# The MLP's second product by a seven-product scheme in three quarters of the hidden units

### What is the reference?

```python
def first_block(...):
    ...
        h = h + cross_attention(rms_norm(h, g_cross[l]), rms_norm(mem, g_mem[l]), w_xq[l], w_xkv[l], w_xo[l])
        a = jnp.square(jax.nn.relu(rms_norm(h, g_mlp[l]) @ w_up[l]))   # w_up 1024 x 4096
        h = h + a @ w_down[l]                                          # w_down 4096 x 1024
    return rms_norm(h, g_final)
```

### Which lines change?

In the first three of the four groups, six groups of 512 hidden units take the place of three of 1024. The first product keeps its arithmetic (8 pieces of 8 chunks). For the second, the panels are taken in pairs (256 outputs), two halves of 256 hidden units and two halves of 512 tokens: a 2 x 2 block product, which Strassen's scheme does in seven products instead of eight. Per pair, GpSimd forms five sums of weight blocks (128 x 256 each) in `comb` and in place, and seven weight blocks are split in two slots instead of four blocks in one. Per group, VectorE forms ten sums of hidden blocks, and fourteen pieces of 128 x 512 are split instead of eight. Each of the 28 products (2 chunks, six matmuls) goes to one of eight banks, and VectorE adds or subtracts it into one or two halves of `h`: 48 such operations per group. Split panels have three places instead of two (the third in `pos_i` and the last chunk of `y`). The last quarter is computed as before.

The diff, cut to its core (the rest adapts counts of semaphores behind the MLP, `mlp_pe`, `mlp_act` and `mlp_dve` to the last quarter alone, and lets `comb` stand in for another buffer later):

```diff
         pos_i = sb("pos_i", [P, T], I32)
+        pos_r = nc.alloc_sbuf_tensor_at("pos_r", [P, T], R, offset=nc.sbuf_base - 4 * T)
         pos_f = pos_i[:, :].bitcast(F)
         arena_t, arena_rt = with_rounded("arena", [P, 17472])
         arena, arena_r = arena_t[:, :], arena_rt[:, :]
@@ -238,20 +239,14 @@
                 pool.wait_ge(S("weight_free"), m + CREDIT)
             split_panel(pool, m, 0, m, m % 2)

...
+        MLP_AT = UNIT_MAIN + 40
+        ST_GROUPS, ST_SLOTS = 6, 12
+        MORE = ST_GROUPS * (ST_SLOTS - 8)
+        MLP_RAW = UNIT_MAIN - KV_ELSEWHERE + 20
+        comb_t = sb("comb", [P, 6 * P])
+        comb = comb_t[:, :]
+        A11, A12, A21, A22 = (slice(2 * x * P, 2 * (x + 1) * P) for x in range(4))
+        SUM6, SUM1, SUM5 = (slice(2 * x * P, 2 * (x + 1) * P) for x in range(3))
+        ST_PLACE = [(w_hi[:, 0, :], w_lo[:, 0, :]), (w_hi[:, 1, :], w_lo[:, 1, :]), (pos_r[:, :], y_r[:, 7, :])]
+        ST_FORM = {"B11": 0, "E6": 1, "B22": 2, "E3": 3, "E1": 4, "E4": 5, "E7": 6, "B12": 7, "B21": 7}
+        ST_UP = [(0, 0), (1, 0), (0, 1), (1, 1), (2, 1), (3, 1), (2, 0), (3, 0)]
+        ST_SQUARE = [("B11", 0), ("B11", 1), ("B12", 0), ("B12", 1), ("B22", 0), ("B22", 1), ("B21", 0), ("B21", 1)]
+        ST_VALUE = [("B11", 0), ("B11", 1), ("B12", 0), ("E6", 0), ("B12", 1), ("E6", 1), ("B22", 0), ("E3", 0), ("E1", 0),
+                    ("B22", 1), ("E3", 1), ("E1", 1), ("B21", 0), ("E4", 0), ("E7", 0), ("B21", 1), ("E4", 1), ("E7", 1)]
+        ST_HIGH = [("B11", 0), ("B11", 1), ("E6", 0), ("E6", 1), ("B22", 0), ("E3", 0), ("E1", 0), ("B22", 1), ("E3", 1), ("E1", 1),
+                   ("E4", 0), ("E7", 0), ("E4", 1), ("E7", 1)]
+        ST_LOW = [("E6", 0), ("E6", 1), ("E3", 0), ("E3", 1), ("E1", 0), ("E1", 1), ("B11", 0), ("B22", 0), ("B11", 1), ("B22", 1),
+                  ("E4", 0), ("E7", 0), ("E4", 1), ("E7", 1)]
+        ST_PRODUCTS = [("E3", 0, 0), ("E6", 0, 2), ("E1", 0, 3), ("B11", 0, 1), ("B22", 1, 2), ("E4", 1, 1), ("E7", 1, 0)]
+        ST_ADDS = [(0, 1, 1, 1), (0, 0, 1, 1), (1, 1, 1, 1), (2, 0, 0, 1), (2, 1, 1, 1), (3, 1, 0, 1), (3, 1, 1, -1), (4, 0, 0, -1), (4, 0, 1, 1),
+                   (5, 0, 0, 1), (5, 1, 0, 1), (6, 0, 0, 1)]
+        def st_added(s, n):
+            return S("dn_evac"), 48 * s + (4 + 12 * (n // 7) + sum(a[0] <= n % 7 for a in ST_ADDS))
+        def columns_of(t, c):
+            return t.rearrange("p (o n) -> p o n", o=2)[:, :, 2 * c * P:2 * (c + 1) * P]
+        def as_two(t):
+            return t[:, 0:4 * P].rearrange("p (o n) -> p o n", o=2)
+        def st_value_at(s, f, x):
+            return S("hid_ready"), 18 * s + (ST_VALUE.index((f, x)) + 1)
+        def st_cols(x):
+            return slice(x * HALF, (x + 1) * HALF)
+        def st_pe(pe, s, first=False):
+            for q, (i, h) in enumerate(ST_UP):
+                if min(x for x in range(8) if ST_UP[x][0] == i) == q:
+                    panel_in(pe, ST_SLOTS * s + (MLP_AT + i))
+                if not first:
+                    pe.wait_ge(*st_added(s - 1, 20 + q))
+                elif q >= 4:
+                    pe.wait_ge(S("dn_evac"), q - 3)
+                hi, lo = ST_PLACE[i % 3]
+                for k in range(KC):
+                    if first and i < 2:
+                        pe.wait_ge(*split_ready("mlp", KC * h + k + 1))
+                    f, m = product(pe, bank((4 + q) % 8), (hi[:, k * P:(k + 1) * P], lo[:, k * P:(k + 1) * P]), u_mlp(k, h * HALF, (h + 1) * HALF),
+                                   k == 0, k == KC - 1)
+                    if k == 0 and frees(ST_UP, q):
+                        f.then_inc(S("weight_free"), 1)
+                m.then_inc(S("mlp_mm"), 1)
+                if first and q == 0:
+                    norm_pe(pe, "mlp", 1)
+            for n in range(28):
+                j, (form, slot, col) = n // 7, ST_PRODUCTS[n % 7]
+                if n % 7 in (0, 4):
+                    panel_in(pe, ST_SLOTS * s + (MLP_AT + 4 + 2 * j + slot))
+                if n < 8:
+                    pe.wait_ge(S("relu_done"), 8 * s + (n + 5 if n < 4 else n - 3))
+                else:
+                    pe.wait_ge(*st_added(s, n - 8))
+                hi, lo = ST_PLACE[(4 + 2 * j + slot) % 3]
+                for x in range(2):
+                    if j == 0:
+                        pe.wait_ge(S("hid_split"), 14 * s + (ST_LOW.index((form, x)) + 1))
+                    at = slice((2 * col + x) * P, (2 * col + x + 1) * P)
+                    f, m = product(pe, bank(n % 8), (hi[:, at], lo[:, at]),
+                                   (y_r[:, ST_FORM[form], st_cols(x)], hid_r[:, ST_FORM[form], st_cols(x)]), x == 0, x == 1)
+                    if n % 7 in (0, 4) and x == 0:
+                        f.then_inc(S("weight_free"), 1)
+                m.then_inc(S("mlp_mm"), 1)
+        def st_place_free(act, s, slot):
+            act.wait_ge(S("weight_free"), ST_SLOTS * s + (MLP_AT + slot - 1 + CREDIT))
+        def st_raw_in(e, s, x, came):
+            e.wait_ge(w_in[x], 64 * s + (16 * (MLP_RAW + came) + 16))
+        def st_act_up(act, s, i):
+            st_place_free(act, s, i)
+            st_raw_in(act, s, i % 2, i // 2)
+            high(act, ST_PLACE[i % 3][0], w_raw[:, i % 2, :]).then_inc(S("w_high"), 1)
+        def st_act_first(act, s, j):
+            st_place_free(act, s, 4 + 2 * j)
+            hi = ST_PLACE[(4 + 2 * j) % 3][0]
+            act.wait_ge(S("st_comb"), 20 * s + (5 * j + 5))
+            high(act, as_two(hi), columns_of(w_raw[:, j % 2, :], 0))
+            high(act, hi[:, 4 * P:8 * P], comb[:, 0:4 * P]).then_inc(S("w_high"), 1)
+        def st_act_second(act, s, j):
+            st_place_free(act, s, 5 + 2 * j)
+            hi = ST_PLACE[(5 + 2 * j) % 3][0]
+            high(act, as_two(hi), columns_of(w_raw[:, j % 2, :], 1))
+            high(act, hi[:, 4 * P:6 * P], comb[:, SUM5]).then_inc(S("w_high"), 1)
+        def st_act_high(act, s, f, x):
+            act.wait_ge(*st_value_at(s, f, x))
+            high(act, y_r[:, ST_FORM[f], st_cols(x)], hid[:, ST_FORM[f], st_cols(x)]).then_inc(S("hid_high"), 1)
+        def st_relu(act, s, q):
+            f, x = ST_SQUARE[q]
+            act.wait_ge(S("mlp_mm"), 36 * s + (q + 1))
+            act.activation(hid[:, ST_FORM[f], st_cols(x)], bank((4 + q) % 8), ACT.Relu).then_inc(S("relu_done"), 1)
+        def st_act(act, s):
+            st_act_up(act, s, 2)
+            for x in range(2):
+                st_relu(act, s, x)
+                st_act_high(act, s, "B11", x)
+            st_relu(act, s, 2)
+            st_act_high(act, s, "E6", 0)
+            st_act_up(act, s, 3)
+            st_relu(act, s, 3)
+            st_act_high(act, s, "E6", 1)
+            st_act_first(act, s, 0)
+            for x in range(2):
+                st_relu(act, s, 4 + x)
+                for f in ("B22", "E3", "E1"):
+                    st_act_high(act, s, f, x)
+            st_relu(act, s, 6)
+            st_act_high(act, s, "E4", 0)
+            st_act_high(act, s, "E7", 0)
+            st_act_second(act, s, 0)
+            st_relu(act, s, 7)
+            st_act_high(act, s, "E4", 1)
+            st_act_high(act, s, "E7", 1)
+            for j in range(1, 4):
+                st_act_first(act, s, j)
+                st_act_second(act, s, j)
+            for i in range(2):
+                st_act_up(act, s + 1, i)
+        def st_pool(pool, s):
+            for i in range(4):
+                pool.wait_ge(S("w_high"), ST_SLOTS * s + (MLP_AT + i + 1))
+                hi, lo = ST_PLACE[i % 3]
+                low(pool, lo, w_raw[:, i % 2, :], hi).then_inc(S("w_split"), 1)
+            for j in range(4):
+                raw = w_raw[:, j % 2, :]
+                pool.wait_ge(S("w_split"), ST_SLOTS * s + (MLP_AT + 4 + 2 * j + CREDIT))
+                st_raw_in(pool, s, j % 2, 2 + j // 2)
+                pool.tensor_tensor(comb[:, SUM6], raw[:, A21], raw[:, A11], ALU.subtract).then_inc(S("st_comb"), 1)
+                pool.tensor_tensor(comb[:, SUM1], raw[:, A11], raw[:, A22], ALU.add).then_inc(S("st_comb"), 1)
+                pool.tensor_tensor(comb[:, SUM5], raw[:, A11], raw[:, A12], ALU.add).then_inc(S("st_comb"), 1)
+                pool.wait_ge(S("st_comb"), 20 * s + (5 * j + 1))
+                pool.tensor_tensor(raw[:, A21], raw[:, A21], raw[:, A22], ALU.add).then_inc(S("st_comb"), 1)
+                pool.wait_ge(S("st_comb"), 20 * s + (5 * j + 3))
+                pool.tensor_tensor(raw[:, A12], raw[:, A12], raw[:, A22], ALU.subtract).then_inc(S("st_comb"), 1)
+                pool.wait_ge(S("w_high"), ST_SLOTS * s + (MLP_AT + 4 + 2 * j + 1))
+                hi, lo = ST_PLACE[(4 + 2 * j) % 3]
+                low(pool, as_two(lo), columns_of(raw, 0), as_two(hi))
+                low(pool, lo[:, 4 * P:8 * P], comb[:, 0:4 * P], hi[:, 4 * P:8 * P]).then_inc(S("w_split"), 1)
+                pool.wait_ge(S("w_high"), ST_SLOTS * s + (MLP_AT + 5 + 2 * j + 1))
```

(196 more changed lines are left out.)

7 lines of the change are left out of this document (4 added, 3 removed).

### Where does the old version spend its time?

How to read it: one execution, slowest core, us unless ns; L and a number is a source line. 1 busy time by engine, 2 the same in 40 slices (tenths; PEclk the granted TensorE clock), 3 DMA queues, 4 the chain that set the end, 5 groups by cost and what they waited for, 6 DMA issues and landing times.

```text
span 2372.6 us, 35603 instructions
## 1 busy us (share of the span) xinstructions
PE 2269.9 (96%) x14924; PEld 1789.4 (75%) x14924; DVE 1179.9 (50%) x1499; ACT 867.0 (37%) x1524; POOL 545.8 (23%) x244
## 2 busy tenths in 40 slices
PE   7999999998999999999999999999999999999997
PEld 4777766665787877778888888888676678778885
DVE  6776746767575554532122122123417476567654
ACT  4444457767444222231131131123325412354321
POOL 2322212121211222222222222122132033222221
PEclk9999999999999999999999999999999999999999
DMA  3211101113131000111111111112220011100022
GB/s 129 80 45 54 54 27 36 54 45 125 49 137 47 27 29 34 45 45 48 51 45 54 45 53 44 45 54 86 75 82 19 19 37 45 39 19 13 4 107 80
DMA packets 35487, 125.88 MB, mean 53 GB/s; under 512 B 3856, under 2 KB 4368, under 8 KB 34704
## 3 DMA queue, kind: packets, MB, share of 16 engines
q1 hardware_dynamic: 30864, 103.30, 13.4%
q10 hardware_dynamic: 4480, 20.49, 2.2%
HBM read 114.34 MB, written 8.91 MB: 52 GB/s over the span
## 4 chain that ended last, share of the span: by engine, by line
PE 83%; DVE 9%; ACT 5%; issue 2%; DMA 1%; ACTq 0%; POOL 0%; DVEq 0%
PE PS L183 22%; PE PS L185 21%; PE PS L184 21%; PE PS L2024 2%; PE PS L749 1%; PE PS L772 1%; PE PS L1197 1%; PE PS L934 1%; PE PS L899 1%; DVE arena L1018 1%; PE PS L916 1%; PE PS L317 1%; PE PS L1634 1%; DVE arena L398 1%; PE PS L1494 1%
## 5 line engine op out<-in xcount | busy, mean ns | idle before, releaser
L183 PE MATMUL PS<-u_r,w_hi 128*128 128x512 f32 x1280 | 517.7, 404 | 20.8 <-DVE y_r L193 7.3
L185 PE MATMUL PS<-u_r,w_lo 128*128 128x512 f32 x1280 | 500.6, 391 | 0.0
L193 POOL TENSOR_TENSOR w_lo<-w_raw,w_hi 128x1024 fp32r<-128x1024 f32 x143 | 363.5, 2542 | 576.9 <-ACT w_hi L189 570.9
L184 PE MATMUL PS<-arena_r,w_hi 128*128 128x512 f32 (+1 forms) x1152 | 434.6, 377 | 0.0
L232 POOL TENSOR_TENSOR w_hi<-w_raw,const 128x1024 fp32r<-128x1024 f32 x77 | 152.4, 1979 | 1139.5 <-PE PS L183 1069.1
L183 PEld LDWEIGHTS PS<-u_r,w_hi 128*128 128x128 f32 x1280 | 241.6, 189 | 82.2 <-DVE y_r L193 8.2
L185 PEld LDWEIGHTS PS<-u_r,w_lo 128*128 128x128 f32 x1280 | 241.3, 188 | 51.8
L184 PEld LDWEIGHTS PS<-arena_r,w_hi 128*128 128x128 f32 x1152 | 216.8, 188 | 40.1 <-issue 0.7
L183 PE MATMUL PS<-h_r,w_hi 128*128 128x512 f32 x512 | 209.4, 409 | 4.2 <-DVE u_r L406 3.7
L185 PE MATMUL PS<-h_r,w_lo 128*128 128x512 f32 x512 | 200.9, 392 | 0.0
L184 PE MATMUL PS<-y_r,w_hi 128*128 128x512 f32 x512 | 200.7, 392 | 0.0
(11 more groups left out here) (406 smaller groups left out, 3593.0 us busy)
## 6 DMA issues: line engine op xcount, KB each, us to landing
w_raw<-in_w SPq DMA_DIRECT2D x174, 512.0 KB, 3.5
arena<-in_w SPq DMA_DIRECT2D x10, 512.0 KB, 4.7
h<-in_xT ACTq DMA_DIRECT2D x1, 4096.0 KB, 14.4
u<-parked_stream ACTq DMA_DIRECT2D x1, 4096.0 KB, 12.5
out<-arena SPq DMA_DIRECT2D x16, 256.0 KB, 2.0
parked_stream<-h ACTq DMA_DIRECT2D x6, 512.0 KB, 2.6
h<-in_xT SPq DMA_DIRECT2D x8, 256.0 KB, 7.3
h<-in_xT ACTq DMA_DIRECT2D x8, 256.0 KB, 9.1
```

The costliest lines, as they stand in the source:

```text
L183: first = pe.matmul(out, a[0], b[0], start=start, stop=False)
L184: pe.matmul(out, a[0], b[1], start=False, stop=False)
L185: return first, pe.matmul(out, a[1], b[0], start=False, stop=stop)
L193: return e.tensor_tensor(out, x, hi_part.bitcast(F), ALU.subtract)
```

### How fast was the old version?

| what | before |
|---|---|
| time, median of three runs | 2368.17 us |
| the profiled execution's own time | 2374.37 us |
| span of its trace | 2372.6 us |
| granted TensorE clock, mean | 0.987 |
| TensorE busy (matmul) | 2269.9 us, 96% of the span |
| VectorE busy | 1179.9 us, 50% |
| ScalarE busy | 867.0 us, 37% |
| GpSimd busy | 545.8 us, 23% |
| TensorE's share of the chain that ended last | 83% |

### What happened to the run time?

Change in run time: +0.57%.

The kernel became slower: 2382.97 us (median of four, 2381.39 to 2384.87) against 2368.94 us for the kernel before beside it (2368.09 to 2370.13), a ratio of 1.0057 with a 95% interval of 1.0044 to 1.0070. That is 14.0 us more, where 2353 us had been forecast.

The account below looks back on a forecast made before the run. TensorE was taken to bound the MLP. From 2368 us, 32.5 saved, 12 of stalls and 3 for late panels gave about 2351, stated as 2353 us for what is not seen, range 2337 to 2374.

Parts of the forecast that it names:

- The saving: TensorE in the MLP: 144 matmuls fewer over six groups, one per 0.226 us, save 32.5 us, all on the path.
- The additions: VectorE, second product: 48 additions of 0.688 us, 33 us, fit in about 38 us per group, leaving VectorE nearly full.
- the stall at the change of products: Where the second product begins, VectorE's chain after the last ReLU delays fourth and sixth products: 2 us per group, 12 in all.
- GpSimd's lateness: Second product: third and fourth pairs of panels come late from GpSimd; 0.5 us per group allowed, 3 us.
- The way to the other side: GpSimd's 256-element sums cost 1 us, VectorE slows it; 7 us stall per group, 42 us, about 2378 us; slower 0.19.

### Why was the prediction wrong?

The main cause: at the change from the first to the second product, GpSimd's work on the weight panels runs beside VectorE's squares, sums and splits of the hidden pieces, and both engines' operations on SBUF are stretched. VectorE's splits took 1.06 us in the mean instead of 0.79, those at the change up to 1.78; TensorE waited for them 4.4 us in a typical group of 512 hidden units and then ran some matmuls at half its clock. Over six groups this cost about 44 us, against 32.6 us saved. With GpSimd's sums and splits of the second product cut to 8 columns (GpSimd silenced, in what follows), and every other operation kept, the kernel took 2340.5 us instead of 2383.0 and VectorE's splits 0.68 us.

- **The saving was right.** 144 matmuls at one per 0.226 us, 32.5 us, was the forecast. With GpSimd silenced, TensorE placed 443 matmuls per 100 us again, as before the change, and the kernel was 28.7 us faster than before; 1.6 us were still lost.
- **The additions were right.** 48 additions of 0.688 us were to fit beside the 38 us of the second product. They took 0.678 us each, also beside GpSimd; one of their operands lies in PSUM. TensorE waited for one of them once, for 1.0 us.
- **The step that failed is the stall at the change of products**, put at 2 us per group, 12 us in all. It measured about 7.3 us per group (44 over six). The chain of VectorE's operations was seen, and the waits came at the fourth and sixth products, as named. But the chain was counted from the last ReLU, as a square, two sums and a split of about 3 us together and then the leftover splits, and its operations were priced at 0.69 to 0.79 us as if VectorE were alone. In the fifth group the last ReLU was done at 1399.8 us and its square began at 1402.1, because the six splits ahead of it took 5.87 us; with GpSimd silenced they took 3.73 us and the square began 0.2 us after the ReLU. (In the changed kernel this lag was 2.3 us in the other groups too, 3.7 us in the first.) From the square of the last piece but one through the split for the sixth product there are 19 operations. With GpSimd silenced they take about 12 us (1366.1 to 1377.9 us), just in time; beside GpSimd they took 18 (1394.4 to 1412.7 us). The kernel before already showed the sign: its split had a mean of 785 ns, an addition of the same size 688 ns. The median of that split was 685 ns and its longest 2533 ns (shortest, median, longest, 1050 to 1500 us):

```profile
L193 DVE TENSOR_TENSOR arena_r<-arena,y_r x41: 684/685/2533, 1051.5 to 1439.1; 128x512 fp32r<-128x512 f32 x41
```

Three of the 41 ran beside a GpSimd split of 2.39 us, and each of the three ended 0.5 us after it; the other 38 met no GpSimd operation. The mean above its neighbours' was contention, not the price of the operation.

- **GpSimd's lateness was the wrong fear.** 3 us were allowed for panels that come late. No wait of TensorE named a panel. A sum of 256 columns took 0.74 us alone and 1.18 us beside VectorE.
- **The way to the other side was right in size by luck, and wrong in direction.** The prediction's strongest case for a slower kernel had VectorE slow GpSimd until a panel is late, 7 us per group and 2378 us. Each engine did slow the other, but TensorE's waits were for VectorE's splits, once for an addition, and never for a panel. The two ask for different remedies: GpSimd had idled for 11 us just ahead of the change of products, but making only its sums there, in a second buffer, left the time at 2382.8 us, because its splits of the next pair still ran beside VectorE's last four splits. With the sums alone cut to a sliver the kernel took 2376.6 us, with the splits alone 2352.4 us: it is mostly the splits.
- **The clock was left out.** Behind waits of 2.4 us and more, 5 to 14 matmuls came 0.43 us apart instead of 0.23, at a granted clock of 0.50 to 0.51 (1.2 GHz), though not behind every such wait: in the fourth group the first one, of 2.9 us, was followed by matmuls at full clock. That was 9.5 us over the groups in the changed kernel, and 12 to 14 in the runs whose longest wait came last: putting one split ahead of one sum shortened the first wait from 2.9 to 1.8 us, and the kernel became 5 us slower.

The Trainium skill, "SBUF — State Buffer", section "Who interferes with whom", says that a VectorE instruction with two SBUF inputs contends with a GpSimd instruction that reads SBUF, while one with at most one SBUF input does not, outside some faster modes. This case's traces agree on both: splits went from 0.68 us alone to 1.2 us and more beside GpSimd, additions with an operand in PSUM stayed at 0.68.

What stays open: the medians grew by 14.0 us, the MLP's stretch in the traces by 11.2; the other 3 us are not explained. Nor are 2 us with GpSimd silenced, where 32.6 us saved and 1.6 lost would leave 31.0 and the medians show 28.7. That the work can be arranged to keep the gain was not shown; both rearrangements tried, which kept all the work, kept the loss.

### What carries over to other kernels?

Fewer matmuls pay only if the operands are ready. A scheme that trades products for sums puts its sums on the engines that feed TensorE, and where the feed is handed over it has to be priced with all engines running, not with the duration of each operation alone. Where VectorE's chain ends a wait, look at what GpSimd does in the same microseconds, and compare an operation's median with its longest: a mean above that of an operation of the same size with an operand in PSUM is a warning. Moving one link of such a chain only moves the wait, until the last link in it ends earlier.

### What did the hardware show that was not expected?

- VectorE and GpSimd, each working back to back on operands in SBUF, stretch each other at once, and by turns: what a VectorE operation loses grows with the GpSimd operation beside it. For 128 x 512 on VectorE 0.68 us became about 1.2 beside 128 x 256 on GpSimd (which itself went from 0.74 to 1.18 us) and 1.75 to 1.78 beside 128 x 512 (which went from 1.3 to 1.7 us). Even GpSimd operations of 8 columns took 0.53 to 0.65 us in such a stretch and 0.20 us outside it.
- Where a wait falls decides what the lower clock costs: seven slow matmuls between two waits cost nothing that the second wait would not have taken, fourteen behind the last wait cost 14 x 0.2 = 2.8 us. In the changed kernel the fourth group, with its slow matmuls behind the last wait, was 90.8 us long, its neighbours 88.0; in it and in the fifth, whose seven lie between the waits, the sixth product began equally long, 9.2 us, after TensorE first stopped.
